# Filler matmuls in the first pairs, behind them and at the head of the pooling of a two-layer diffusion trunk

### What does this kernel compute?

```python
D_MODEL, SEQ, CTX_LEN, DEPTH, D_FF = 1024, 512, 256, 2, 2816

def modulate(x, g, shift, scale):
    return rms_norm(x, g) * (1 + scale) + shift

def swiglu(h, w_in, w_out):
    gate, up = jnp.split(h @ w_in, 2, axis=-1)
    return (jax.nn.silu(gate) * up) @ w_out

def ffn_half_step(xs, md, k, g, w_in, w_out):
    h = modulate(xs, g, md[3 * k], md[3 * k + 1])
    return xs + 0.5 * md[3 * k + 2] * swiglu(h, w_in, w_out)

def pool_mix(h, w, b, scale):
    ...
    mean = (cs[:, hi, grp] - cs[:, lo, grp]) / (hi - lo).astype(jnp.float32)[None, :, :, None]
    d = (mean - hf).astype(h.dtype)
    y = jnp.einsum('bngi,gio->bngo', d, w) + b
    return y.reshape(h.shape) * scale
```

### Which lines change?

A helper `turn_over(n)` issues n matmuls of the identity by the identity, 128x128 in f32, into columns 256 to 383 of the third bank of `pv`, which nothing reads. It is called in `first_unit` where `late_ctx` holds (FFNs 1, 2 and 3): 4 ahead of the waits for chunks 1, 2 and 3 of channel 0, 3 ahead of channel 1, and 18 behind the pair; and once with 24 at the head of the pooling.

```diff
+            def turn_over(n):
+
+                for _ in range(n):
+                    pe.matmul(pv[:, 2, 2 * P:3 * P], ident[:], ident[:], start=True, stop=True)
+
             def first_unit(i, b, late_ctx):
 
                 for ch in range(2):
+                    if ch and late_ctx:
+                        turn_over(3)
                     pe.wait_ge(split_ready[ch], b + 2)
                     pe.wait_ge(psum_used[ch], b + 1)
                     for j in range(4):
+                        if j and ch == 0 and late_ctx:
+                            turn_over(4)
                         pe.wait_ge(h_ready[0], DC * i + j + 1)
                         chunk_seg(i, ch, 0, j, DC, h_hi, h_lo)
                 if late_ctx:
...
                         if j == DC - 1:
                             last.then_inc(unit_done[ch], 1)
+                if late_ctx:
+                    turn_over(18)
...
             def pool_pe():
 
+                turn_over(24)
                 for ch in range(2):
                     pe.wait_ge(split_ready[ch], PAIR_POOL + 2)
                 mix_in(0, 0)
```

### What does the profiler show before the change?

The page is one execution under the profiler, slowest core; times in us unless marked ns, Lnnn a source line. Parts: engine busy times, 40 slices in busy tenths (PEclk is TensorE's granted clock), DMA queues, the critical chain, the costliest instruction groups (busy, mean ns, idle before and its releaser), DMA issues.

```text
span 2661.5 us, 39473 instructions
## 1 busy us (share of the span) xinstructions
PE 2550.5 (96%) x14907; PEld 2220.7 (83%) x14907; DVE 1418.7 (53%) x2114; ACT 835.3 (31%) x1207; POOL 444.1 (17%) x527
## 2 busy tenths in 40 slices
PE   6999999998899999999899999999799998899999
PEld 6788888887788888888788888888789986788887
DVE  6788666224688867872522222222677775433332
ACT  1333223212533323331322212211455553342221
POOL 2012111002211111110100000001377761000000
PEclk6899999999899999999999999999899999899999
DMA  6355443221055544442112212222101102233332
GB/s 217 107 151 159 137 128 101 63 76 43 17 158 152 159 119 143 140 132 63 36 59 63 73 53 63 62 72 57 48 25 47 47 16 57 70 95 97 92 104 86
DMA packets 363023, 238.58 MB, mean 90 GB/s; under 512 B 6769, under 2 KB 361682, under 8 KB 362962
## 3 DMA queue, kind: packets, MB, share of 16 engines
q1 hardware_dynamic: 361120, 237.00, 30.6%
q10 hardware_dynamic: 1842, 0.77, 0.1%
HBM read 235.65 MB, written 2.10 MB: 89 GB/s over the span
## 4 chain that ended last, share of the span: by engine, by line
PE 89%; DVE 5%; issue 2%; ACT 2%; POOL 1%; DMA 0%; SPq 0%; ACTq 0%; DVEq 0%; POOLq 0%
PE pu L1018 73%; PE pv L1230 5%; PE pu L1026 5%; PE pu L1267 1%; DVE h_lo L1601 1%; PE pv L1258 1%; PE pu L1248 1%; DVE xn L1593 1%; PE pv L1095 1%; DVE w_lo L1472 1%; POOL sqa L534 1%; DVE mx L1680 1%; PE pu L1354 1%; DVE a L1699 0%; ACT e L890 0%
## 5 line engine op out<-in xcount | busy, mean ns | idle before, releaser
L1018 PE MATMUL pu<-h_hi,w_hi 128*128 128x512 f32 x2384 | 668.5, 349 | 14.5 <-DVE w_lo L1472 14.5
L1018 PE MATMUL pu<-h_lo,w_hi 128*128 128x512 f32 x2384 | 663.6, 347 | 0.0
L1018 PE MATMUL pu<-h_hi,w_lo 128*128 128x512 f32 x2384 | 662.5, 346 | 0.0
L1472 DVE TENSOR_TENSOR w_lo<-w_raw,w_hi 128x1024 fp32r<-128x1024 f32 (+1 forms) x250 | 358.5, 1434 | 396.0 <-ACT w_hi L671 387.6
L671 ACT ACTIVATE w_hi<-w_raw 128x1024 fp32r<-128x1024 f32 (+1 forms) x250 | 284.4, 1140 | 705.7 <-PE pu L1018 673.5
L1018 PEld LDWEIGHTS pu<-h_hi,w_hi 128*128 128x128 f32 x2384 | 378.3, 189 | 75.5 <-DVE w_lo L1472 8.2
L1018 PEld LDWEIGHTS pu<-h_lo,w_hi 128*128 128x128 f32 x2384 | 379.0, 189 | 60.4
L1018 PEld LDWEIGHTS pu<-h_hi,w_lo 128*128 128x128 f32 x2384 | 378.1, 189 | 60.7
L1489 DVE SCALAR_TENSOR_TENSOR ada_acc<-ada_raw,cs,ada_acc 128x384 f32<-128x384 f32 x588 | 337.3, 615 | 10.7 <-DVE ada_acc L1489 1.8
L1018 PE MATMUL pu<-a_hi,w_hi 128*128 128x512 f32 x1100 | 305.7, 346 | 0.6
L1018 PE MATMUL pu<-a_hi,w_lo 128*128 128x512 f32 x1100 | 304.8, 345 | 0.0
(11 more groups left out here) (200 smaller groups left out, 2984.8 us busy)
## 6 DMA issues: line engine op xcount, KB each, us to landing
w_raw<-in_ffn_w_in SPq DMA_DIRECT2D x176, 512.0 KB, 3.9
ada_raw<-in_ada_w SPq DMA_DIRECT2D x84, 768.0 KB, 4.7
w_raw<-in_ffn_w_out SPq DMA_DIRECT2D x64, 704.0 KB, 4.6
w_raw<-in_diff_w_qkv SPq DMA_DIRECT2D x24, 512.0 KB, 5.3
first_h<-in_ada_w SPq DMA_DIRECT2D x4, 1536.0 KB, 19.7
w_raw<-in_diff_w_o SPq DMA_DIRECT2D x8, 512.0 KB, 3.9
first_own<-in_ada_w SPq DMA_DIRECT2D x2, 1536.0 KB, 19.0
xstage<-in_x SPq DMA_DIRECT2D x4, 512.0 KB, 5.3
```

What stands on the lines that cost most here:

```text
L1018: last = pe.matmul(banks(ch, s_), w[:, j, :], r[:, SEG[s_]], start=(j == 0 and i == 0), stop=(j == k - 1 and i == 2))
L1472: dve.tensor_tensor(w_lo[:, ch, 0:k * P], w_raw[:, ch, 0:k * P], w_hi[:, ch, 0:k * P].bitcast(F32), ALU.subtract).then_inc(split_ready[ch], 1)
```

### What were the times without the change?

| | |
|---|---|
| time, median of 3 | 2661.54 us (2659.71 to 2662.74) |
| profiled execution: its time, its span | 2663.32 us, 2661.5 us |
| mean granted TensorE clock | 0.972 |
| PE busy | 2550.5 us (96%), 14907 matmuls |
| DVE busy | 1418.7 us (53%) |
| ACT busy | 835.3 us (31%) |
| POOL busy | 444.1 us (17%) |
| chain that ended last | PE 89%, DVE 5%, issue 2%, ACT 2%, POOL 1% |

### What was expected?

TensorE was taken to set the end, waiting on VectorE and then running slowly for a while. Terms -1.8 - 3.3 + 3.0 - 1.7 - 1.7 = -5.5 us gave 2656 us, range 2650 to 2664 us.

### Did it help?

The edit hardly moved the run time (-0.23%).

The changed kernel takes 2655.95 us (median of 20 runs, 2648.53 to 2660.87) against 2662.18 us before (20 runs): a ratio of 0.9977, 95% interval 0.9971 to 0.9984, so 4.3 to 7.7 us are won. The profiled execution took 2653.68 us with a span of 2651.9 us. Its span is 9.6 us under the one of before, but 2.1 us of that were already there at the tail of FFN 0 (625.95 before, 623.86 after), where the two kernels are the same. So a single profile shows what happens at a place, and the medians show the totals.

What follows compares the result with a forecast made beforehand.

Steps and rivals of the forecast that it cites:

- The price of a filler: Each filler, recorded as two instructions, costs 0.23 us at full clock, from spreads at 0.91 us for eight.
- First pairs: Inside the first pairs: faster products, less three fillers on the path, win 1.1 us at each of three places, 3.3 in all.
- Behind the pairs: After the pair: 18 fillers add 3.0 us in FFNs 1 and 3; faster products win 1.7 each in FFNs 2 and 3.
- Pooling head: Head of the pooling: 24 fillers, 5.5 us, fit the idle 8.1 us and speed the first 36 products, saving 1.8 us.
- The strongest way to the other side: Unfilled waits drop the clock, half-speed fillers add some 15 us, half won back: about 2669 us; chance of slower 0.15.

### Why the total was right, and which step missed

The main cause of the gain is that the fillers inside the first pairs keep TensorE streaming through its waits for normalised rows, so that its clock, which before fell to half in those waits or right behind them, is up for the products that follow. Before, it stood at 0.50 from 705.4 to 715.6 in FFN 1, from 1299.3 to 1302.7 in FFN 2 and from 2275.5 to 2289.2 in FFN 3; with the change it was back at 1.00 from 706.0 on in FFN 1 and did not fall ahead of the sums of squares in FFNs 2 and 3. Nor is it one lucky profile: the last twelve products ahead of the sums took 2.76 to 2.78 us in FFNs 1 and 2 in all four kernels with these fillers, and the 15 products on the chain there took 5.28 to 6.53 us in the three kernels without. With these fillers alone the kernel took 0.9984 of before (0.9974 to 0.9994, 4.3 us by the ratio), out of 0.9977 (6.1 us) for the whole change. With the fillers behind the pairs alone it took 0.9990 (0.9980 to 0.9999). These intervals overlap, so that the inner fillers carry most of the gain rests on the chain: 3.3 us won inside the pairs against 0.6 us behind them, as reckoned below. With fillers of the same number in the same places that stream one column instead of 128, TensorE was as busy by the record (97% of the span both times), but the clock fell all the same in two of the three pairs (0.51 over a stretch of 7 us without a gap in FFN 3), and the kernel was slower than before by 7.5 to 16.2 us. The mean granted clock of single executions goes the same way: 0.970 to 0.975 in 50 executions before, 0.976 to 0.980 in 20 with the change, 0.968 to 0.973 in 6 with one-column fillers.

The page "TensorE: Matmul & The Clock Gate" of the Trainium skill, Part 1, says that the slow state is the default and that activity releases it. The trace agrees where TensorE idles or streams full products and fillers: with the change it idled from 696.9, the clock fell at 699.2, work began again at 701.2 and the clock came back at 706.0. The 7 us of one-column fillers do not fit it: TensorE was busy by the record for all of them, and the clock was 0.51.

The prediction gave 2656 us and the measurement is 2655.95, but the closeness is partly luck. Term by term:

- The price of a filler: predicted 0.23 us, measured 5.36/24 = 0.22 at full clock. Right. At half clock eight instructions took 1.71 us, 0.43 us a filler.
- First pairs: predicted 1.1 us won in each of three places, 3.3 in all, with the fillers mostly in waits. In FFN 2 the stretch from the first products on the chain to the products behind the sums of squares went from 7.83 us (1298.83 to 1306.66) to 6.95 (1293.67 to 1300.62), in FFN 3 from 6.30 (2276.75 to 2283.05) to 4.73 (2269.79 to 2274.52). In FFN 1 the same stretch won 1.71 us (8.39 to 6.68), but 0.84 us were lost ahead of it, from the low half of the first normalised rows to its start (702.15 to 711.02 before, 698.73 to 708.44 after): the clock was already low there, and fillers at half speed held up the next products. That makes 0.88 + 1.57 + 0.87 = 3.3 us. The sum was right; that the fillers stand mostly in waits did not hold in FFN 1.
- Behind the pairs: predicted 3.0 us added in FFNs 1 and 3, 3.4 us won by a clock that stays up in FFNs 2 and 3. From the pair's last 48 products to the next unit FFN 1 took 1.2 us longer (9.99 to 11.19) and FFN 3 1.39 us (9.81 to 11.20), 2.6 in all. From there to the tail FFN 2 shrank from 518.08 to 516.58 us, and the rest of the kernel from FFN 3 on from 361.94 to 360.22, 3.2 in all; at the place itself, the 3.4 us at half clock behind FFN 2's pair are gone. Right to within the spread of single profiles: two other kernels with the same fillers behind FFN 2's pair, also at 1.00, took 513.4 us where this one took 516.58. Behind FFN 3's pair they are nearly even with before (+1.39 and -1.72), and in one profile without them the clock did not fall there at all (360.40 us to the end), so that place may be a cost in some runs.
- Pooling head: predicted 1.8 us won because 24 fillers, 5.5 us, fit into the idle 8.1 us. This is the step that failed: the 2.6 us of the wait that they leave empty were not expected to matter. They end 2.76 us too early; the clock was still 1.00 when the products began, fell 0.3 us later and stayed low for 3.4 us, and the 36 products took 6.04 us instead of the 4.3 that the prediction reckoned with. Without any fillers there the 36 took between 6.02 and 7.06 us in four profiles, so 6.04 is no gain to speak of, and the kernel without the 24 ran at 0.9981 beside 0.9977 with them. With 36 fillers, as long as the wait, the products took 4.55 us at 1.00 throughout, so 2.0 us was the most to be won there; alone, even that moved the time by nothing that was measured (1.0000, 0.9991 to 1.0009).

What stood in for the missing 1.8 us: the sum of the local terms is -3.3 + 2.6 - 3.2 - 0.5 = -4.4 us, inside the measured 4.3 to 7.7. The rest is not settled. The prediction left out the 18 products behind the sums of squares, which took 1.7 us less in the three FFNs together in this pair of profiles (5.81, 5.70 and 4.21 us before; 5.99, 4.54 and 3.47 with the change). Part of that is a clock that fell or not by chance: in FFN 2 they took 5.91 us with the inner fillers alone and 6.02 with 36 at the pooling, and 4.55 in a kernel with fillers at the pooling alone. Not all of the difference between two profiles is the clock, either: the ordinary units of FFN 1, alike in both kernels and at 1.00 in both, took 529.97 us before (737.29 to 1267.26) and 527.75 with the change (734.37 to 1262.12); what made that difference is open.

The same part of that page of the Trainium skill says that the number of slow matmuls varies between runs of one kernel. These traces agree: the 36 pooling products took 6.02 to 7.06 us in four kernels that are alike up to there.

The strongest way to the other side, that the clock would fall in waits that got no filler and the fillers would run at half speed on the path, did happen in part. Ahead of FFN 1's first pair the clock fell at 699.2, and the first eight filler instructions took 1.71 us; that cost the 0.84 us above, not the 15 us feared. The 18 products behind the sums, ahead of which TensorE waits without a filler, took 5.99 us there (5.81 before).

### What carries over to other kernels?

The waits of TensorE here were paid twice, in themselves and in the slow products behind them, and fillers of full width in the wait took back much of the second part at 0.22 us apiece. How long the run of fillers lasts matters: at the pooling head 2.76 us left idle behind 24 of them let the 36 products take 6.04 us, and none left idle behind 36 of them gave 4.55. Fillers that outlast the wait are paid in full: the eighteen behind two of the pairs put off the next unit by 1.2 and 1.4 us. Where single profiles differ by 2 us ahead of the change, a term of 2 us has to be read at its place and cannot be claimed from the total.

### What was not expected of the hardware?

TensorE counted as busy for all of 7.00 us by its matmul and weight-load records, and was granted 0.51 of its clock, while one-column products ran between the real ones. With 128 columns in the same places of that FFN the clock stood at 1.00 until 2276.1, behind the sums of squares. In FFN 2 it stayed up with one column too.

The clock of a place differs between executions of kernels that are alike up to there, and with it the time: the 36 pooling products took 6.02, 6.51, 6.97 and 7.06 us in four profiles with no filler ahead of them.
